# Expert layer: y gated and split as it leaves its banks, and scattered with a matrix of ones in two split products

## What was changed

`y_copy` becomes `y_hi`: ScalarE multiplies y by the gate of its slot (`gcol`, one column) while it leaves the bank, and writes fp32r. A new `y_lo` on VectorE, at the top of each job's body, reads the bank again, multiplies and subtracts. The scatter matrix becomes ones (`oneS`), and each of its four products becomes two fp32r ones. `select_slots`, run once a job in its first chunk, gets two more operations and one more wait for its own result.

```diff
-            def scatter(sel, y, b0, done):
+            def scatter(sel, b0, done):
                 for t in range(TT):
                     for c in range(2):
-                        mm(bank[b0 + 2 * t + c][:], sel[:, t * P:(t + 1) * P], y[:, c * 512:(c + 1) * 512],
-                           True, True).then_inc(done, 1)
+                        cut = slice(c * 512, (c + 1) * 512)
+                        mm(bank[b0 + 2 * t + c][:], sel[:, t * P:(t + 1) * P], yhi[:, cut], True, False)
+                        mm(bank[b0 + 2 * t + c][:], sel[:, t * P:(t + 1) * P], ylo[:, cut], False, True).then_inc(done, 1)
...
                 def scatter_last():
-                    pe.wait_ge(yc_s, n * 2 + 2)
-                    pe.wait_ge(gst_s, n + 1)
-                    scatter(selS, ysb, 4, sca_s)
+                    pe.wait_ge(yl_s, n * 2 + 2)
+                    scatter(oneS, 4, sca_s)
...
-            def y_copy():
+            def y_hi():
                 for c in range(2):
-                    copy(ysb[:, c * 512:(c + 1) * 512], bank[4 + c][:], yc_s)
+                    nc.scalar.activation(yhi[:, c * 512:(c + 1) * 512], bank[4 + c][:], ACT.Copy,
+                                         scale=gcol).then_inc(yc_s, 1)
...
                 def y_last():
+                    act.wait_ge(gst_s, n + 1)
                     act.wait_ge(w_used, n * JOBG + moe_base)
-                    y_copy()
+                    y_hi()
...
-                nc.vector.memset(selS, 0.0).then_inc(gst_s, 1)
+                for t in range(TT):
+                    nc.vector.tensor_scalar(oneS[:, t * P:(t + 1) * P], ident, 0.0, None, ALU.mult)
+                nc.vector.memset(gcol, 0.0).then_inc(gst_s, 1)
...
             def select_slots(to, tmp, idx, done, step):
...
                 step(m)
-                tt(to, to, tmp, ALU.add).then_inc(done, 1)
+                step(tt(to, to, tmp, ALU.add))
+                nc.vector.tensor_scalar(oneS, to, 0.0, None, ALU.is_gt)
+                nc.vector.tensor_reduce(gcol, to, AX_X, ALU.add).then_inc(done, 1)
+
+            def y_lo(n):
+                for c in range(2):
+                    cut = slice(c * 512, (c + 1) * 512)
+                    dve.wait_ge(yc_s, n * 2 + c + 1)
+                    nc.vector.scalar_tensor_tensor(out=ylo[:, cut], in0=bank[4 + c][:], scalar=gcol,
+                                                   in1=yhi[:, cut].bitcast(F32), op0=ALU.mult,
+                                                   op1=ALU.subtract).then_inc(yl_s, 1)
...
             with dve.Fori(0, njobs) as n:
                 base_v[0] = n * STEPS
                 wide = read_wide(dve, n)
+                y_lo(n)
...
+            y_lo(njobs)
```

More of the change, by code:

```diff
@@ L122, in build_trunk @@
         actg = pflat[:, 0:1024].rearrange("p (t f) -> p t f", t=TT)
-        ysb = pflat[:, 1024:2048]
         rows = pflat[:, 2048:3072].rearrange("p (c s) -> p c s", c=4)
@@ L126, in build_trunk @@
         selS = pflat[:, 3328:3584]
+        spare = hT[:].rearrange("p v k s -> p (v k s)")[:, 2 * KD * P:4 * KD * P]
+        yhi, ylo = spare[:, 0:D], spare[:, D:2 * D]
+        oneS = actT[:].rearrange("p v t b s -> p (v t b s)")[:, 4 * P:4 * P + SEQ]
         tmpS = pflat[:, 3584:3840]
@@ L196, in build_trunk @@
         sidx = cols(2)
+        gcol = cols(1)
         assert at[0] <= 640
@@ L260, in build_trunk @@
         sel_s, gth_s, xhi_s, xlo_s = sem("sel_ready"), sem("gathered"), sem("job_x_hi"), sem("job_x_lo")
-        gst_s, yc_s, sca_s, xadd_s = sem("gated_sel_ready"), sem("y_copied"), sem("scattered"), sem("x_added")
+        gst_s, yc_s, sca_s, xadd_s = sem("slot_sel_and_gates_ready"), sem("gated_y_hi"), sem("scattered"), sem("x_added")
+        yl_s = sem("gated_y_lo")
         yz_s = sem("y_zeroed")
@@ L940, in _ @@
                            scatter_last, gather_next, y_free, job_split)
-            pe.wait_ge(yc_s, njobs * 2 + 2)
-            pe.wait_ge(gst_s, njobs + 1)
-            scatter(selS, ysb, 4, sca_s)
+            pe.wait_ge(yl_s, njobs * 2 + 2)
+            scatter(oneS, 4, sca_s)
         @block.scalar
@@ L1244, in _ @@
                     packed(n * JOBG + moe_base, granule, n * JF, y_last, x_next)
+            act.wait_ge(gst_s, njobs + 1)
             act.wait_ge(w_used, njobs * JOBG + moe_base)
-            y_copy()
+            y_hi()
         @block.vector
@@ L1671, in _ @@
             start_steps = steps[0]
-            STEPS = 3
+            STEPS = 4
             with dve.Fori(0, njobs) as n:
```

## The computation

```python
def moe_swiglu(h, w_router, e_gate, e_up, e_down):
    t = h.reshape(B * S, D)                       # 256 x 1024
    logits = (t @ w_router).astype(jnp.float32)
    top_vals, top_idx = lax.top_k(logits, TOP_K)  # TOP_K = 2, N_EXPERTS = 8
    top_w = jax.nn.softmax(top_vals, axis=-1)
    gates = jnp.sum(jax.nn.one_hot(top_idx, N_EXPERTS) * top_w[..., None], axis=1)
    out = jnp.zeros_like(t)
    for e in range(N_EXPERTS):
        out = out + gates[:, e:e + 1] * swiglu(t, e_gate[e], e_up[e], e_down[e])   # D_FF = 3584
    return out.reshape(B, S, D)
```

## Where the time went without the edit

| | |
|---|---|
| median of three runs | 1557.2 us (1556.93 to 1564.24) |
| the profiled execution's own time | 1561.99 us |
| its span | 1560.2 us |
| mean granted TensorE clock | 0.99 |
| TensorE matmul busy | 1491.7 us (96%) |
| VectorE busy | 1139.1 us (73%) |
| ScalarE busy | 966.4 us (62%) |
| queue q1, its packets' share of the 16 DMA engines' span | 79.2% |
| chain that ended last | PE 71%, DVE 12%, ACT 6%, issue 6%, DMA 3% |

### Its profile

The page is one execution under the profiler, slowest core; times in us unless marked ns, Lnnn a source line. Parts: engine busy times, 40 slices in busy tenths (PEclk is TensorE's granted clock), DMA queues, the critical chain, the costliest instruction groups (busy, mean ns, idle before and its releaser), DMA issues.

```text
span 1560.2 us, 20102 instructions
## 1 busy us (share of the span) xinstructions
PE 1491.7 (96%) x6756; PEld 1159.5 (74%) x6757; DVE 1139.1 (73%) x926; ACT 966.4 (62%) x888; POOL 11.4 (1%) x24
## 2 busy tenths in 40 slices
PE   7989999999888999999999999999999999999998
PEld 5778888877776676677887887776777888676676
DVE  4665445445757778878887987877887987877877
ACT  4654333434636667766775776676676676767775
POOL 0010000000000000000000000000000000000000
PEclk9999999999979999999999999999999999999999
DMA  9366555541063999998998999899999899899995
GB/s 336 104 120 215 189 188 188 188 161 68 26 262 113 397 400 347 397 400 326 369 376 301 337 356 393 304 396 392 366 398 390 320 369 379 302 400 387 373 397 217
DMA packets 180561, 466.26 MB, mean 299 GB/s; under 512 B 7447, under 2 KB 9623, under 8 KB 162488
## 3 DMA queue, kind: packets, MB, share of 16 engines
q1 hardware_dynamic: 179408, 462.66, 79.2%
q0 software_dynamic: 1120, 3.25, 1.5%
q10 hardware_dynamic: 8, 0.00, 0.0%
HBM read 464.84 MB, written 1.05 MB: 299 GB/s over the span
## 4 chain that ended last, share of the span: by engine, by line
PE 71%; DVE 12%; ACT 6%; issue 6%; DMA 3%; DVEq 0%; ACTq 0%; SPq 0%
PE bank L496 69%; DVE wlo L1261 8%; ACT whi L960 5%; DMA raw<-in_e_up_dram 2%; DMA raw<-in_e_gate_dram 1%; DVE xs L1261 1%; PE bank L690 1%; DVE hT L1261 1%; PE bank L519 1%; DVE probs L1261 0%; ACT zs L1173 0%; DVE actT L1261 0%; ACT hT L998 0%; PE bank L638 0%; ACT probs L1059 0%
## 5 line engine op out<-in xcount | busy, mean ns | idle before, releaser
L1261 DVE TENSOR_TENSOR wlo<-raw,whi 128x2048 fp32r<-128x2048 f32 (+1 forms) x349 | 794.2, 2284 | 239.0 <-ACT whi L960 235.5
L960 ACT ACTIVATE whi<-raw 128x2048 fp32r<-128x2048 f32 x347 | 662.2, 1914 | 292.3 <-PE bank L496 216.4
L496 PE MATMUL bank<-whi,hT 128*128 128x512 f32 (+1 forms) x2112 | 737.6, 400 | 36.1 <-DVE wlo L1261 23.2
L496 PE MATMUL bank<-wlo,hT 128*128 128x512 f32 (+1 forms) x1392 | 543.8, 391 | 0.0
L496 PEld LDWEIGHTS bank<-whi,hT 128*128 128x128 f32 x2112 | 400.4, 191 | 147.1 <-DVE wlo L1261 43.6
L496 PEld LDWEIGHTS bank<-wlo,hT 128*128 128x128 f32 x1392 | 265.2, 191 | 50.3 <-issue 2.1
L496 PE MATMUL bank<-whi,actT 128*128 128x512 f32 x752 | 266.3, 409 | 3.9 <-DVE actT L1261 3.8
L496 PE MATMUL bank<-wlo,actT 128*128 128x512 f32 x472 | 185.9, 394 | 0.0
L496 PEld LDWEIGHTS bank<-whi,actT 128*128 128x128 f32 x752 | 141.9, 189 | 51.0 <-DVE wlo L1261 13.1
L496 PE MATMUL bank<-raw,zs 128*128 128x512 f32 x288 | 129.4, 592 | 0.0
L496 PEld LDWEIGHTS bank<-cst,zs 128*128 128x128 f32 x704 | 97.6, 195 | 13.6 <-issue 7.7
(11 more groups left out here) (155 smaller groups left out, 766.6 us busy)
## 6 DMA issues: line engine op xcount, KB each, us to landing
raw<-in_e_down_dram SPq DMA_DIRECT2D x126, 1024.0 KB, 7.9
raw<-in_e_up_dram SPq DMA_DIRECT2D x108, 1024.0 KB, 9.4
raw<-in_e_gate_dram SPq DMA_DIRECT2D x90, 1024.0 KB, 9.9
probsT<-in_e_gate_dram SPq DMA_DIRECT2D x18, 1024.0 KB, 6.4
raw<-in_ffn_gate_dram SPq DMA_DIRECT2D x14, 1024.0 KB, 5.1
raw<-in_ffn_up_dram SPq DMA_DIRECT2D x14, 1024.0 KB, 5.0
raw<-in_ffn_down_dram SPq DMA_DIRECT2D x14, 1024.0 KB, 4.8
raw<-in_w_in_dram SPq DMA_DIRECT2D x9, 1024.0 KB, 5.1
```

The source lines that it names most:

```text
L496: return nc.tensor.matmul(o, a, b, start=start, stop=stop)
L960: nc.scalar.activation(whi[:, off % SPL, :], src, ACT.Copy).then_inc(hi_ready, count)
L1261: return nc.vector.tensor_tensor(o, a, b, op)
```

## A guess before measuring

The prediction took VectorE's chain, from granule 3's split through the adds, to set the pace at job starts. It summed 1557.2 + 2 - 0.5 = 1558.7, less a little at the starts: 1558.0 us, range 1553.0 to 1562.0.

## On the chip

The edit hardly moved the run time (+0.37%).

Timed in turn on the same chips, the changed kernel takes 1564.16 us (median of 20 runs, 1561.66 to 1572.77), the kernel before 1558.96 us (median of 20, 1556.78 to 1564.99). The ratio is 1.0037, with a 95% interval of 1.0024 to 1.0049: about 5 to 6 us slower. The single traces don't show this by their spans (1560.2 us before, 1559.6 us after), because the time up to granule 5 of the first job differs from execution to execution by more than that. They have to be compared stage by stage.

What follows compares the result with a forecast made beforehand.

Steps and rivals of the forecast that it cites:

- The main part: At job starts: VectorE's chain sets the pace, so almost none of 17 us of saved TensorE scatter work reaches the end.
- The 0.7 us: At job starts: the gap perhaps gives a little back, taking the sum from 1558.7 to 1558.0 us.
- the rival: At job starts: ScalarE's and VectorE's work moves earlier, half of 17 us kept, 1548.5 us; faster by over 0.5%: 0.09.
- The low part of y hidden in an idle stretch: On VectorE ahead of granule 3's split: y_lo costs about 1.28 us, hidden by 2.49 us of idle time.
- Two more operations in select_slots: In select_slots on VectorE: about 0.43 us each, of which 0.2 us a job shows, 2 us in all.
- The last scatter: Behind the loop: gains 1.75 us, pays one y_lo step of 0.64 us, held by the adds; net about 0.5 us.
- The base: Whole kernel before the change: 1557.2 us, the time to which the forecast's terms were added.

## Review

### Why the prediction was wrong

The main cause of the slowdown is the code behind the loop. From the last job's last splits to the end, the changed kernel takes 13.41 us in each of its two traces, the kernel before 10.02 and 10.03 us: 3.4 us of the 5.2 us by which the medians differ (1564.16 against 1558.96 us). There `y_lo` stands behind a split that nobody needs, TensorE is idle for 4.8 us instead of 1.3 ahead of the last scatter, and the scatter then runs at the lower clock. With the last scatter alone put back as it was, this stretch took 10.04 us and the kernel 1561.20 us.

- **The main part, that the shorter scatter in the loop gives almost nothing: right.** The forecast was that VectorE's chain from granule 3's split through the adds to x sets the pace at a job's start and that TensorE only waits longer. The scatter fell from 3.59 to 2.02 us, and the time from a job's granule 0 to its granule 5 stayed the same within 0.03 us (16.0, 17.6 and 24.3 us for the second to fourth job). The 0.7 us that the forecast let these starts give back did not come either. With the low products of y left out as well, the fourth job's scatter took 1.09 us instead of 2.00, TensorE's wait for VectorE grew from 0.23 to 1.15 us, and the kernel took 1563.91 us. So the rival, that half of the 17 us of TensorE work is kept, is ruled out.
- **The low part of y hidden in an idle stretch: right in the loop.** It took 1.40 us for both halves, 1.28 had been taken, and VectorE's idle time ahead of granule 3 fell from 2.49 to 1.20 us.
- **Two more operations in select_slots, 2 us over nine jobs: about right as a sum, wrong in its spread.** They take 0.29 and 0.41 us, not 0.43 each. The wide jobs, where the chunk is paced by TensorE and VectorE had just enough slack, pay 0.43 us each (105.35 to 105.79 us from granule 5 to the next job's granule 0); the packed ones behind the first are held back by 0.65 us up to their granule 17 and have made it up by their end, where the splits wait for DMA, as the forecast had it. That is 1.3 us, and the kernel before with these operations alone showed the same 105.78 us and took 1561.03 us. In the first job they cost between nothing and 1.3 us more: from its granule 5 on it took 99.54 and 98.15 us in the two traces without them and 99.3 to 99.5 us in the six with them. The chain after has them in the third job, which is wide, ahead of granule 10:

```profile
731.57 0.44 DVE probs L1267
...
732.24 0.41 DVE small L1607
732.65 2.21 DVE wlo L1267
...
734.91 3.07 PE bank L500 x12
```

  Before, the chain there is TensorE alone:

```profile
729.96 12.26 PE bank L496 x53
```

- **The last scatter, a gain of 0.5 us: this is the step that failed.** It was reckoned as 1.75 us less scatter, one `y_lo` step of 0.64 us more, and adds that hold it. Measured, it is a loss of 3.4 us. Three things were missed. First, `y_lo` stands in VectorE's program order behind the split of a granule that belongs to no job: 2.2 us of work that nobody needs, and that nobody had waited for to start the scatter. TensorE's wait went from 1.34 to 4.79 us. With `y_lo` moved ahead of that split in the last job, the wait was 2.61 us and the stretch 11.37 us. Second, the scatter waits for both halves of `y_lo`, so it pays 1.3 us and not 0.64; with `y_lo` ahead of the split, the stretch was still 1.3 us longer than before. Third, the gain itself was not there to be had: before, the adds began at 1554.55 us when the useless split ended, 2.0 us after the scatter's start, and not when its first bank was full; after, the clock was at its lower level, 1.2 GHz, and the eight products took 3.78 us instead of 2.0. These three are not to be added up: moving `y_lo` ahead took away the first and nearly all of the third together, and gave back 2.0 us.
- **The base.** The forecast 1558.0 us was 0.8 us above the three runs it started from (1557.2 us). Twenty runs have their median at 1558.96 us, so 1.8 us of the miss was there with no change at all. The range ended at 1562.0 us. Without the 3.4 us behind the loop the time would have been about 1560.8 us, inside it.

The counted parts are 3.4 + 1.3 = 4.7 us, beside 5.2 us by the medians and 3.7 to 7.6 us by the ratio's interval. The rest is not settled: it may be the first job, and the unchanged kernel, measured again, had a median 4.1 us above its own other copy's, at a ratio of 1.0017 (0.9996 to 1.0038). What the lower clock in the last scatter costs was not run by itself. An estimate from the rows is about 1.4 us: the adds could have followed 0.6 us apart, as in the 2.48 us for four, instead of 0.86, and begun about 0.6 us sooner, half of the 1.26 us that lay between the scatter's start and the first add.

### What to carry to other kernels

Code behind a loop is not the loop's last turn. What an idle stretch hides inside the loop has to be looked at once more at its end, on the engine that now carries it: what stands ahead of it in program order there, and is that work still wanted by anyone?

When a busy engine loses work at a place where its next instruction already shows a wait for another engine (0.17 us here), and that other engine's chain does not itself wait for the lost work, the gain turns into a longer wait. And when the change is a few tenths of a per cent, compare stages cut by the same instruction: here the jobs' starts, the wide jobs and the stretch behind the loop repeat within 0.03 us, while whole executions differ by several microseconds.

### What the runs showed of the hardware

- One plain f32 product of 128x128 by 128x512 is two records, 0.43 us each at the full clock; the fp32r product is one, 0.23 us. At the lower clock the fp32r products start 0.43 us apart (eight in 3.78 us), so two split products at 1.2 GHz (0.86 us) cost what one plain product costs at 2.4 GHz.
- In the three traces with a wait of 4.8 us ahead of the last scatter, the clock was at its lower level for all of that scatter (granted clock 0.50, 3.78 us), and in the one with 2.6 us it fell during it (2.53 us); in the four with a wait of 1.3 us it stayed at its higher level throughout. With the 2.61 us wait, a stretch around the scatter has both levels in its mean:

```profile
1551.00:1555.00 4.00, 2.53 (x8) 0.73 0.00 0
```

- The time up to granule 5 of the first job varied from 485.9 to 495.4 us between traces, with no order by kernel. Around the first job each trace has stretches at the lower clock: one shows a granted clock of 0.67 for 460 to 480 us (before), another 0.81 (after).
